# Attention with the ones beside the values: one full-width matmul for outputs and sums, in a two-layer decoder trunk on 8 cores

## The chip, the cores and the metric

The kernel runs on all eight cores of one Trainium2 chip. Each core computes two of the 16 sequences from end to end, and no core waits for another. The metric is the device time in microseconds (us) of the slowest core; the profile is one execution, read on its slowest core, core 2.

## The reference, cut to what matters

The model has two layers over x of 16 x 2048 x 1024. Layer 0 is a gated linear recurrence followed by a gated feed-forward with a short causal convolution ("ConvFFN"). Keys and values for two key/value heads of 64 are computed once from its result. Layer 1 is sliding-window attention over those keys and values, then a second ConvFFN. The part that the change touches:

```
scores = einsum('bnqhgd,bnkhd->bnhgqk', qb, kband) * scale      # blocks of 128 queries, 256 keys
m      = max(max(scores), sink)
p      = exp(scores - m)
denom  = sum(p, axis=-1) + exp(sink - m)
o      = einsum('bnhgqk,bnkhd->bnqhgd', p / denom, vband)        # 16 heads of 64, 8 for each key/value head
```

The kernel leaves the maximum out and forms exp(score), and divides the finished output by (sum of exp(score) + exp(sink)).

## The kernel before

A core walks its two sequences in four tiles of 512 positions. `schedule()` (line 200) writes one list of units, and each engine's program walks that same list, so that the order on every engine is the list's order, with semaphores between engines. The list has 17 slots. A slot pairs one "light" tile (recurrence or attention, the other sequence) with one ConvFFN tile: steps 0 to 23 carry the 24 up-projections (L734), steps 24 to 31 the eight down-projections, each in two halves of 12 matmuls (L749). Eight slots are attention slots.

`a_plan` (line 172) sets the attention units. The eight heads of query projections (L759) are done in the first steps. Then come eight **groups**: one block of 128 queries and half of the heads each. `halves` puts the score and exponential (`score`, `prob`) of groups 0 to 7 at steps 24, 25, 26, 27, 28, 29, 30 and 30.5, and the product with the values (`pv`, `normo`) of a group beside the scores of the next, that of group 7 at 31.5. So between two groups there are 24 down-projection matmuls, but only 12 between those of group 5 and group 6. After step 31 comes the output projection `oproj` (L826), whose first matmul waits for the last `normo` (L822 to 824).

A group is worked as follows. Scores: four matmuls of 64 rows by 128 columns (L792), one per key block and key/value head g. ScalarE takes the exponential of each to a tile pT (L1022), GpSimd masks it (L1344, L1347). In `pv` (L794 to 815) each pT, a job of 128 keys by 4 heads by 128 queries, meets the values: bank 6 + g has outputs in columns 0 to 255 and sums in columns 256 to 511, even heads on partitions 0 to 63 and odd heads on 64 to 127. That is four matmuls of 64 columns, two with the values (L810) and two with ones (L813), each streaming 256 columns. In the first block of a sequence a group has two jobs instead of four; 248 jobs in all. In `normo`, once for each g, ScalarE takes the logarithm of the sums plus the sink, one instruction for each of two heads (L1036), then exp(-x) (L1040), and VectorE multiplies outputs by it into attT (L1197), which also frees the bank for the next group's `pv`. Line 1039 waits for both logarithms.

`vproj` (L999) copies the values to `Vsb`, one buffer for each sequence and parity of the tile. GpSimd begins with a wait for the constants (L1203) and then casts weights.

Of the kernel before, what the change touches and what calls it, by code (L numbers as in the profile page):

```python
# [7 lines left out]
BF16 = mybir.dt.bfloat16  # L8
I32 = mybir.dt.int32
AF = mybir.ActivationFunctionType  # L10
# [293 lines left out]
def build_program():  # L304
# [56 lines left out]
    hal = buf("hal", [48, 2], F32)  # L361
    hal2 = buf("hal2", [48], F32)
    Kf = [[buf(f"Kf{s}{p}", [T], BF16) for p in range(2)] for s in range(NSEQ)]
    Vsb = [[buf(f"V{s}{p}", [NB, 128], BF16) for p in range(2)] for s in range(NSEQ)]

    wup_s = [buf(f"wup{i}", [KD, 2, 128], BF16) for i in range(3)]
    wd_s = [buf(f"wd{i}", [NPAIR // 2, 128], BF16) for i in range(NWD)]
# [136 lines left out]
    pt_free = semaphore("pt_free")  # L504
    rec_ln = semaphore("rec_ln")
    rec_full = semaphore("rec_full")

    def cw(j, i):
        return recc[:, j, i:i + 1]
# [126 lines left out]
    def tensor_program(pe):  # L636
# [25 lines left out]
        for u in order:  # L662
# [98 lines left out]
            elif kind == "vproj":  # L761
                w = light_weight(u, 0)
                bk = take(7, u)
                for blk in range(NB):
                    for k in range(KD):
                        i = pe.matmul(bk[:, blk * 128:(blk + 1) * 128], l_xn[:, k, blk * 128:(blk + 1) * 128], w[:, k, :],
                                      start=k == 0, stop=k == KD - 1)
                i.then_inc(bank_full[7])
            elif kind == "ms":
                _, s, t, n = u  # L770
                b = 7 if n < 3 or n % 2 else 6
                bk = take(b, u)
                pe.wait_ge(qsq_full, nth[("proj", s, t, n)] + 1)
                pe.matmul(bk, bones_bf, head_s[n % 5]["qsq"], start=True, stop=True).then_inc(bank_full[b])
            elif kind == "rot":
                _, s, t, n = u
                b = 6 if n % 2 == 0 else 7
                bk = take(b, u)
                qb, qn = bank_of[("proj", s, t, n)]
                pe.wait_ge(bank_free[qb], qn)  # L780
                pe.matmul(bk, rt_bf, head_s[n % 5]["qnb"], start=True, stop=True).then_inc(bank_full[b])
            elif kind == "score":
                _, s, t, n = u
                i_, hg, kbs = groups_of[t][n]
                if n == 0:
                    pe.wait_ge(rot_full, nth[("rot", s, t, KD)] + 1)
                for j in range(2 * len(kbs)):
                    kb, g = kbs[j // 2], j % 2
                    rows = slice(g * 64, (g + 1) * 64)
                    b = (4 if n == 0 else 2) + j  # L790
                    bk = take(b, u + (j,))
                    pe.matmul(bk, Kf[s][kb // NB % 2][rows, kb % NB * 128:(kb % NB + 1) * 128],  # L792
                              qrot[rows, 4 * hg:4 * hg + 4, i_ * 128:(i_ + 1) * 128], start=True, stop=True).then_inc(bank_full[b])
            elif kind == "pv":  # L794
                _, s, t, n = u
                i_, hg, kbs = groups_of[t][n]
                if n == 0:
                    vb, vn = bank_of[("vproj", s, t)]
                    pe.wait_ge(bank_free[vb], vn)
                for j in range(2 * len(kbs)):  # L800
                    kb, g = kbs[j // 2], j % 2
                    rows = slice(g * 64, (g + 1) * 64)
                    b = 6 + g
                    first, last = j < 2, j // 2 == len(kbs) - 1
                    if first:
                        take(b, ("normo", s, t, n, g))
                    pe.wait_ge(mask_full, job_no[(s, t, n, j)] + 1)
                    pT3 = p_s[j].rearrange("p (a b) -> p a b", a=4)
                    for par in range(2):
                        pe.matmul(ps[b][par * 64:(par + 1) * 64, 0:256], Vsb[s][kb // NB % 2][:, kb % NB, rows],  # L810
                                  pT3[:, par:4:2, :], start=first, stop=False, skip_group_check=True)
                    for par in range(2):
                        i = pe.matmul(ps[b][par * 64:(par + 1) * 64, 256:512], ones_bf[:, 0:64], pT3[:, par:4:2, :],  # L813
                                      start=False, stop=last, skip_group_check=True)
                    i.then_inc(bank_full[b] if last else pt_free)
            elif kind == "oproj":
                _, s, t, m = u
                w = light_weight(u, 0)
                b = light_bank()
                bk = take(b, u)  # L820
                if m == 0:
                    for g in range(2):  # L822
                        ob_, on_ = bank_of[("normo", s, t, len(groups_of[t]) - 1, g)]
                        pe.wait_ge(bank_free[ob_], on_)
                for c in range(KD):
                    i = pe.matmul(bk, w[:, c, :], attT[:, c, :], start=c == 0, stop=c == KD - 1)  # L826
                i.then_inc(bank_full[b])


    def scalar_program(act):  # L830
# [28 lines left out]
        for u in order:  # L859
# [135 lines left out]
            elif kind == "vproj":  # L995
                _, s, t = u
                b, n = bank_of[u]
                act.wait_ge(bank_full[b], n)
                act.activation(out=Vsb[s][t % 2], in_=ps[b].rearrange("p (a b) -> p a b", a=NB),  # L999
                               func=AF.Copy).then_inc(bank_free[b])  # L1000
            elif kind == "ms":
                _, s, t, n = u
# [20 lines left out]
            elif kind == "normo":  # L1023
# [7 lines left out]
                act.wait_ge(bank_full[b], nn)  # L1031
                if n_rec >= 2:
                    act.wait_ge(bank_free[b], nn - 1)
                for hh in range(2):
                    e = 4 * g + 2 * hg + hh
                    act.activation(out=rec[:, hh * 128:(hh + 1) * 128], in_=ps[b][:, 256 + hh * 128:384 + hh * 128], func=AF.Ln,  # L1036
                                   bias=sk[:, e:e + 1]).then_inc(rec_ln)
                n_rec += 1
                act.wait_ge(rec_ln, 2 * n_rec)
                act.activation(out=rec, in_=rec, func=AF.Exp, scale=-1.0).then_inc(rec_full)  # L1040


    def vector_program(dve):
# [25 lines left out]
        for u in order:  # L1069
# [119 lines left out]
            elif kind == "normo":  # L1189
                _, s, t, n, g = u  # L1190
                i_, hg, _ = groups_of[t][n]
                pr0 = 4 * g + 2 * hg
                b, n = bank_of[u]
                rec = rec_s[n_rec % 2]
                n_rec += 1
                dve.wait_ge(rec_full, n_rec)
                dve.tensor_tensor(out=attT[:, pr0:pr0 + 2, i_ * 128:(i_ + 1) * 128],  # L1197
                                  in0=ps[b][:, 0:256].rearrange("p (a b) -> p a b", a=2),
                                  in1=rec.rearrange("p (a b) -> p a b", a=2), op=ALU.mult).then_inc(bank_free[b])


    def gpsimd_program(pool):
        pool.wait_ge(const_in, 16 * N_CONST)  # L1203
        n_rh = n_fh = n_ls = n_fs = 0
        for u in order:
# [265 lines left out]
def prepare_shared(inp):  # L1471
# [62 lines left out]
    qn = np.asarray(inp["q_norm"][0], f)  # L1534
    kn = np.asarray(inp["k_norm"], f)
    o["qk_g"] = np.ascontiguousarray(np.stack([np.tile(qn, 2), np.tile(kn, 2)], 1))
    o["sinks_p"] = np.repeat(np.asarray(inp["sinks"][0], f).reshape(NH // 2, 2).T, 64, 0)
    ones = np.ones((128, 128), f)
    bones = np.zeros((128, 128), f)
    bones[:64, :64] = 1  # L1540
# [42 lines left out]
```

## Time and profile before

| | us |
|---|---|
| median of 3 runs | 3284.09 |
| lowest and highest run | 3280.87, 3739.11 |
| profiled execution, its own time | 3285.81 |
| its span on core 2 | 3284.1 |
| TensorE matmul busy | 3024.2 (92%) |
| VectorE, ScalarE, GpSimd busy | 2063.3 (63%), 1931.7 (59%), 1656.3 (50%) |
| spans of the eight cores | 3256.4 to 3284.1 |

The busy time of a line joins overlapping instructions, while the mean duration of one matmul includes its fill and drain; what a matmul costs in a stream is the distance between two starts. In a timeline a row may join neighbouring instructions (x2, x24), and gives the start of the first and the time to the end of the last.

### The profile page before, as it was taken

The page shows a single profiled execution, that of the slowest core. Times are in us where ns is not written, and L with a number is a line of the kernel's source. Part 1 is how long each engine was busy: PE and PEld are TensorE (multiplying, and loading weights), DVE is VectorE, ACT ScalarE, POOL GpSimd, SP SyncE. Part 2 cuts the span into 40 slices and gives each one's busy share as a digit, 9 for nine tenths or more (in the row PEclk, how much of TensorE's full clock was granted, in tenths as well). Part 3 has the DMA queues.
Part 4 walks back from the last instruction along what each step waited for, and adds up shares of the span by engine and source line. Part 5 has one row for each costly group of instructions (what it writes and reads, how often), then busy time and mean ns, then how long its engine had stood idle before and what let it go on. Part 6 is the DMA issues. An engine that isn't in the chain of part 4 may idle for free.

```text
span 3284.1 us, 55976 instructions; the slowest of 8 cores (3256.4 to 3284.1 us)
## 1 busy us (share of the span) xinstructions
PE 3024.2 (92%) x14299; PEld 1346.5 (41%) x14584; DVE 2063.3 (63%) x2868; ACT 1931.7 (59%) x3920; POOL 1656.3 (50%) x1823
## 2 busy tenths in 40 slices
PE   5498989978999999999999999999999999999999
PEld 1143334433444444444444444444444444444444
DVE  4487375662875857566585875747387684747564
ACT  3456366654672746666584674767666383767643
POOL 3849655575362554535264372535436174544532
PEclk9699999988999999999999999999999999999999
DMA  8489864897455444444445444444445445334434
GB/s 255 155 283 303 287 193 137 267 311 262 152 160 186 148 145 134 133 132 158 155 167 172 151 150 140 131 132 156 143 154 179 157 142 159 129 120 139 154 123 161
DMA packets 192243, 567.68 MB, mean 173 GB/s; under 512 B 22464, under 2 KB 32576, under 8 KB 185792
## 3 DMA queue, kind: packets, MB, share of 16 engines
q1 hardware_dynamic: 182720, 530.54, 50.6%
q10 hardware_dynamic: 9216, 33.56, 2.9%
q8 instruction: 131, 2.15, 0.3%
q14 instruction: 176, 1.44, 0.2%
HBM read 494.15 MB, written 69.86 MB: 172 GB/s over the span
## 4 chain that ended last, share of the span: by engine, by line
PE 61%; DVE 14%; issue 9%; DMA 6%; ACT 5%; POOL 5%; SPq 0%; DVEq 0%; ACTq 0%; POOLq 0%; another core or an unknown queue 0%
PE psum L734 28%; PE psum L749 17%; DVE acc L1096 4%; PE psum L699 4%; PE psum L718 3%; DVE agv L1139 3%; PE psum L759 3%; DVE fxn L1066 2%; PE psum L707 2%; DVE lxn L1064 1%; PE psum L826 1%; ACT L835 1%; PE psum L810 1%; ACT ra L945 1%; DMA w_up_b<-wup 1%
## 5 line engine op out<-in xcount | busy, mean ns | idle before, releaser
L734 PE MATMUL psum<-fxn,wup 128*128 128x512 bf16 x6029 | 1397.1, 385 | 89.1 <-DVE agv L1143 33.3
L734 PEld LDWEIGHTS psum<-fxn,wup 128*128 128x128 bf16 x6144 | 603.2, 99 | 854.4 <-issue 211.1
L966 ACT ACTIVATE agv<-psum,ffnc 128x512 f32<-128x512 f32 x768 | 588.7, 783 | 416.3 <-PE psum L734 336.6
L749 PE MATMUL psum<-actb,wd 128*128 128x512 bf16 x2995 | 675.1, 380 | 10.6 <-POOL wd L1226 2.4
L1139 DVE SCALAR_TENSOR_TENSOR agv<-psum,ffnc,agv 128x511 f32<-128x511 f32 x768 | 570.7, 743 | 152.3 <-ACT tails_f L970 137.9
L1143 DVE SCALAR_TENSOR_TENSOR agv<-psum,ffnc,agv 128x510 f32<-128x510 f32 x768 | 574.8, 748 | 81.9 <-DVE agv L1139 2.7
L1323 POOL TENSOR_TENSOR actb<-agv 128x512 bf16<-128x512 f32 x384 | 503.5, 1326 | 128.3 <-ACT agv L981 80.2
L749 PEld LDWEIGHTS psum<-actb,wd 128*128 128x128 bf16 x3072 | 294.9, 98 | 367.9 <-issue 26.6
L1058 DVE TENSOR_TENSOR h<-psum,h 128x512 f32<-128x512 f32 x256 | 173.6, 688 | 424.8 <-PE psum L749 283.3
L1309 POOL TENSOR_TENSOR agv<-agv,hal 128x4 f32<-128x4 f32 x288 | 67.7, 235 | 724.7 <-DVE agv L1139 708.9
L981 ACT ACTIVATE agv<-agv 128x512 f32<-128x512 f32 x384 | 229.6, 627 | 33.8 <-POOL agv L1309 29.7
L1197 DVE TENSOR_TENSOR attT<-psum,rec 128x256 bf16<-128x256 f32 x128 | 54.4, 425 | 285.1 <-ACT rec L1040 285.1
L699 PE MATMUL psum<-lxn,lw 128*128 128x512 bf16 x696 | 173.7, 392 | 24.6 <-DMA lw<-w_gate_b 11.3
L1022 ACT ACTIVATE pT<-psum 128x512 bf16<-128x512 f32 x248 | 129.3, 601 | 100.8 <-PE psum L813 100.7
L903 ACT ACTIVATE fsq<-h 128x512 bf16<-128x512 f32 x128 | 77.7, 627 | 184.8 <-DVE h L1058 142.5
L718 PE MATMUL psum<-xo,lw 128*128 128x512 bf16 x685 | 160.5, 386 | 25.3 <-POOL xo L1291 18.4
L691 PE MATMUL psum<-lxn,lw 128*128 128x512 bf16 x696 | 167.3, 390 | 12.7 <-DVE xo L1100 8.8
L835 ACT ACT_TABLE_LOAD x115 | 147.5, 1283 | 10.0 <-DMA sk<-sinks_p 6.2
L1096 DVE SCALAR_TENSOR_TENSOR acc<-psum,recc,acc 128x511 f32<-128x511 f32 (+1 forms) x176 | 131.1, 745 | 31.9 <-ACT tails_r L918 22.7
L759 PE MATMUL psum<-lxn,lw 128*128 128x512 bf16 x552 | 134.5, 383 | 16.3 <-DVE h L1058 8.1
L1285 POOL TENSOR_TENSOR tu<-tu,s 128x512 f32<-128x512 f32 x88 | 131.2, 1514 | 13.1 <-ACT s L955 13.1
L915 ACT ACTIVATE acc<-psum,recc 128x512 f32<-128x512 f32 x88 | 68.5, 779 | 116.0 <-DVE xo L1107 78.8
(113 smaller groups left out, 3455.4 us busy)
## 6 DMA issues: line engine op xcount, KB each, us to landing
wup<-w_up_b SPq DMA_DIRECT2D x336, 512.0 KB, 3.7
wd<-w_down_b SPq DMA_DIRECT2D x224, 384.0 KB, 3.5
stage<-w_up SPq DMA_DIRECT2D x48, 1024.0 KB, 9.6
w_up_b<-wup SPq DMA_DIRECT2D x48, 512.0 KB, 10.7
stage<-w_down SPq DMA_DIRECT2D x32, 768.0 KB, 9.6
lw<-w_in_b SPq DMA_DIRECT2D x77, 256.0 KB, 3.3
lw<-w_gate_b SPq DMA_DIRECT2D x77, 256.0 KB, 4.2
lw<-w_out_b SPq DMA_DIRECT2D x56, 352.0 KB, 6.6
```

The source lines that it names most:

```text
L699: i = pe.matmul(bk, w[:, k, :], l_xn[:, k, :], start=k == 0, stop=k == KD - 1)
L718: i = pe.matmul(bk, w[:, k, :], xo[:, k, :], start=k == 0, stop=k == NJ - 1)
L734: i = pe.matmul(bk, w[:, k, g, :], f_xn[:, k, :], start=k == 0, stop=k == KD - 1)
L749: i = pe.matmul(ps[b], wd_s[n % NWD][:, k % (NPAIR // 2), :], actb[:, k, :], start=k == 0, stop=k == NPAIR - 1)
L759: i = pe.matmul(bk, w[:, k, :], l_xn[:, k, :], start=k == 0, stop=k == KD - 1)
L835: act.preload_act_table_set(name)
L966: act.activation(out=acc[:, g, :], in_=ps[b], func=AF.Identity, bias=ffnc[:, l, ch, 3:4], scale=ffnc[:, l, ch, 2:3]).then_inc(facc_full)
L981: act.activation(out=ag, in_=ag, func=AF.Gelu_apprx_tanh).then_inc(gelu_full)
L1096: dve.scalar_tensor_tensor(out=acc[:, 1 + i:T], in0=bk[:, 0:T - 1 - i], scalar=cw(j, 2 - i), in1=acc[:, 1 + i:T], op0=ALU.mult, op1=ALU.ad ...
L1139: dve.scalar_tensor_tensor(out=acc[:, g, 1:T], in0=ps[b][:, 0:T - 1], scalar=ffnc[:, l, ch, 1:2], in1=acc[:, g, 1:T], op0=ALU.mult, op1=AL ...
L1143: dve.scalar_tensor_tensor(out=acc[:, g, 2:T], in0=ps[b][:, 0:T - 2], scalar=ffnc[:, l, ch, 0:1], in1=acc[:, g, 2:T], op0=ALU.mult, op1=AL ...
L1323: pool.tensor_tensor(out=actb[:, c, :], in0=acc[:, 0, :], in1=acc[:, 1, :], op=ALU.mult).then_inc(actb_full)
```

## The change

A value buffer now holds, for each key block, five pieces of 64 columns: ones, values of head 0, ones, values of head 1, ones. The ones are written once by GpSimd at its very start. A stationary operand of 128 neighbouring columns is then either [values, ones] or [ones, values]. A job is two matmuls of 128 columns: the even heads go to columns 0 to 255 of the bank and have outputs on partitions 0 to 63 and sums on 64 to 127; the odd heads go to columns 256 to 511, the other way round. ScalarE takes four logarithms of 64 partitions each instead of two of 128, reading one half of the partitions and writing the other; VectorE multiplies in two halves of 64 partitions. The bank is free after the second; a new semaphore says that the first is done, and the output projection waits for both. The sinks' layout is turned round to match. The diff below has, in this order, the buffer, `pv` and `oproj` of TensorE, `vproj` and `normo` of ScalarE, `normo` of VectorE, GpSimd's start and the sinks.

```
-    Vsb = [[buf(f"V{s}{p}", [NB, 128], BF16) for p in range(2)] for s in range(NSEQ)]
+    Vsb = [[buf(f"V{s}{p}", [NB, 5, 64], BF16) for p in range(2)] for s in range(NSEQ)]
...
                     for par in range(2):
-                        pe.matmul(ps[b][par * 64:(par + 1) * 64, 0:256], Vsb[s][kb // NB % 2][:, kb % NB, rows],
-                                  pT3[:, par:4:2, :], start=first, stop=False, skip_group_check=True)
-                    for par in range(2):
-                        i = pe.matmul(ps[b][par * 64:(par + 1) * 64, 256:512], ones_bf[:, 0:64], pT3[:, par:4:2, :],
-                                      start=False, stop=last, skip_group_check=True)
+                        left = 2 * g + 1 - par
+                        i = pe.matmul(ps[b][:, par * 256:(par + 1) * 256], Vsb[s][kb // NB % 2][:, kb % NB, left:left + 2, :],
+                                      pT3[:, par:4:2, :], start=first and par == 0, stop=last, skip_group_check=True)
...
-                        ob_, on_ = bank_of[("normo", s, t, len(groups_of[t]) - 1, g)]
+                        last = ("normo", s, t, len(groups_of[t]) - 1, g)
+                        ob_, on_ = bank_of[last]
                         pe.wait_ge(bank_free[ob_], on_)
+                        pe.wait_ge(att_half, nth[last] + 1)
...
-                act.activation(out=Vsb[s][t % 2], in_=ps[b].rearrange("p (a b) -> p a b", a=NB),
+                if nth[u] == 0:
+                    act.wait_ge(ones_set, 2 * NSEQ)
+                act.activation(out=Vsb[s][t % 2][:, :, 1:4:2, :], in_=ps[b].rearrange("p (a g b) -> p a g b", a=NB, g=2),
                                func=AF.Copy).then_inc(bank_free[b])
...
-                for hh in range(2):
-                    e = 4 * g + 2 * hg + hh
-                    act.activation(out=rec[:, hh * 128:(hh + 1) * 128], in_=ps[b][:, 256 + hh * 128:384 + hh * 128], func=AF.Ln,
-                                   bias=sk[:, e:e + 1]).then_inc(rec_ln)
+                for par in range(2):
+                    own, other = slice(par * 64, par * 64 + 64), slice(64 - par * 64, 128 - par * 64)
+                    for hh in range(2):
+                        e = 4 * g + 2 * hg + hh
+                        first = par * 256 + hh * 128
+                        act.activation(out=rec[own, hh * 128:(hh + 1) * 128], in_=ps[b][other, first:first + 128], func=AF.Ln,
+                                       bias=sk[other, e:e + 1]).then_inc(rec_ln)
                 n_rec += 1
-                act.wait_ge(rec_ln, 2 * n_rec)
+                act.wait_ge(rec_ln, 4 * n_rec)
...
-                dve.tensor_tensor(out=attT[:, pr0:pr0 + 2, i_ * 128:(i_ + 1) * 128],
-                                  in0=ps[b][:, 0:256].rearrange("p (a b) -> p a b", a=2),
-                                  in1=rec.rearrange("p (a b) -> p a b", a=2), op=ALU.mult).then_inc(bank_free[b])
+                for par in range(2):
+                    own = slice(par * 64, par * 64 + 64)
+                    dve.tensor_tensor(out=attT[own, pr0:pr0 + 2, i_ * 128:(i_ + 1) * 128],
+                                      in0=ps[b][own, par * 256:(par + 1) * 256].rearrange("p (a b) -> p a b", a=2),
+                                      in1=rec[own].rearrange("p (a b) -> p a b", a=2),
+                                      op=ALU.mult).then_inc(att_half if par == 0 else bank_free[b])
...
+        for s in range(NSEQ):
+            for p in range(2):
+                pool.memset(Vsb[s][p][:, :, 0:5:2, :], 1.0).then_inc(ones_set)
         pool.wait_ge(const_in, 16 * N_CONST)
...
-    o["sinks_p"] = np.repeat(np.asarray(inp["sinks"][0], f).reshape(NH // 2, 2).T, 64, 0)
+    o["sinks_p"] = np.repeat(np.asarray(inp["sinks"][0], f).reshape(NH // 2, 2).T[::-1], 64, 0)
```

## Rows read from the trace of the kernel before

**Rows 1.** The page: busy time of the engines.

```profile
PE 3024.2 (92%) x14299; PEld 1346.5 (41%) x14584; DVE 2063.3 (63%) x2868; ACT 1931.7 (59%) x3920; POOL 1656.3 (50%) x1823
```

**Rows 2.** The chain of waits that ended last, share of the span by engine.

```profile
PE 61%; DVE 14%; issue 9%; DMA 6%; ACT 5%; POOL 5%; SPq 0%; DVEq 0%; ACTq 0%; POOLq 0%; another core or an unknown queue 0%
```

**Rows 3.** Groups by line and shape: xcount | busy us, mean ns | idle before.

```profile
L810 PE MATMUL psum<-pT,V 128*64 128x256 bf16 x496 | 61.3, 279 | 7.5 <-DVE attT L1197 4.0 <-POOL pT L1344 1.4 <-POOL pT L1347 0.9
L1036 ACT ACTIVATE rec<-psum,sk 128x128 f32<-128x128 f32 x256 | 80.3, 372 | 21.4 <-PE psum L813 21.4
L813 PE MATMUL psum<-pT,cmat_s 128*64 128x256 bf16 x496 | 60.0, 272 | 0.0
L1197 DVE TENSOR_TENSOR attT<-psum,rec 128x256 bf16<-128x256 f32 x128 | 54.4, 425 | 285.1 <-ACT rec L1040 285.1
L766 PEld LDWEIGHTS psum<-lw,lxn 128*128 128x128 bf16 x256 | 14.9, 98 | 1.8
```

**Rows 4.** Timeline of TensorE, value projection: start, us, engine line, xcount.

```profile
2966.23 1.95 PE L766 MATMUL psum<-lw,lxn 128*128 128x128 bf16 x32
2968.01 3.62 PE L759 MATMUL psum<-lxn,lw 128*128 128x512 bf16 x15
```

**Rows 5.** Timeline of TensorE, one group of the last attention slot.

```profile
3086.90 0.61 PE L792 MATMUL psum<-qrot,Kf 64*128 64x512 bf16 x4
3087.44 0.30 PE L810 MATMUL psum<-pT,V 128*64 128x256 bf16 x2
3087.57 0.28 PE L813 MATMUL psum<-pT,cmat_s 128*64 128x256 bf16 x2
...
3088.23 0.28 PE L813 MATMUL psum<-pT,cmat_s 128*64 128x256 bf16 x2
3088.43 5.35 PE L749 MATMUL psum<-actb,wd 128*128 128x512 bf16 x23
3093.72 0.60 PE L792 MATMUL psum<-qrot,Kf 64*128 64x512 bf16 x4
```

**Rows 6.** Timeline of ScalarE, an evenly spaced group, last slot.

```profile
3101.64 2.06 ACT L1022 ACTIVATE pT<-psum 128x512 bf16<-128x512 f32 x4 [2.71 <-PE psum L813]
```

**Rows 7.** Timeline of ScalarE, slot before it, with squares of layer 0 in it.

```profile
2932.93 2.06 ACT L1022 ACTIVATE pT<-psum 128x512 bf16<-128x512 f32 x4 [1.91 <-PE psum L813]
```

**Rows 8.** Timeline of TensorE, products of groups 5, 6 and 7.

```profile
3119.14 0.30 PE L810 MATMUL psum<-pT,V 128*64 128x256 bf16 x2
...
3120.16 0.30 PE L810 MATMUL psum<-pT,V 128*64 128x256 bf16 x2 [0.61 <-DVE attT L1197]
3126.22 0.30 PE L810 MATMUL psum<-pT,V 128*64 128x256 bf16 x2
...
3130.06 5.12 PE L826 MATMUL psum<-attT,lw 128*128 128x512 bf16 x22
```

**Rows 9.** Timeline of ScalarE between them: group 5's second half.

```profile
3118.27 0.61 ACT L1036 ACTIVATE rec<-psum,sk 128x128 f32<-128x128 f32 x2
3118.97 0.42 ACT L1040 ACTIVATE rec<-rec 128x256 f32<-128x256 f32 x1
```

**Rows 10.** Timeline of VectorE there.

```profile
3119.49 0.42 DVE L1197 TENSOR_TENSOR attT<-psum,rec 128x256 bf16<-128x256 f32 x1 [0.60 <-ACT rec L1040]
...
3124.45 0.42 DVE L1197 TENSOR_TENSOR attT<-psum,rec 128x256 bf16<-128x256 f32 x1 [0.60 <-ACT rec L1040]
3124.79 0.68 DVE L1058 TENSOR_TENSOR h<-psum,h 128x512 f32<-128x512 f32 x1
...
3129.49 0.42 DVE L1197 TENSOR_TENSOR attT<-psum,rec 128x256 bf16<-128x256 f32 x1 [0.60 <-ACT rec L1040]
```

**Rows 11.** Timeline of VectorE, end of the fourth attention slot.

```profile
1590.54 0.42 DVE L1197 TENSOR_TENSOR attT<-psum,rec 128x256 bf16<-128x256 f32 x1 [0.60 <-ACT rec L1040]
```

**Rows 12.** Timeline of TensorE there.

```profile
1591.53 4.70 PE L826 MATMUL psum<-attT,lw 128*128 128x512 bf16 x20
```

**Rows 13.** Timeline of GpSimd, start of the program.

```profile
12.24 1.04 POOL L1226 CAST lw<-stage 128x1024 bf16<-128x1024 f32 x1 [11.55 <-DMA stage<-w_in]
```

More of the change, by code:

```diff
@@ L506, in build_program @@
     rec_full = semaphore("rec_full")
+    att_half = semaphore("att_half")
+    ones_set = semaphore("ones_set")
     def cw(j, i):
@@ L801, in tensor_program @@
                     kb, g = kbs[j // 2], j % 2
-                    rows = slice(g * 64, (g + 1) * 64)
                     b = 6 + g
```

## The prediction

> **What bounds the kernel now.** I read the busy times first: TensorE works in 92% of the span, the next engine in 63% [rows 1]. Then the chain of waits: it runs through TensorE for 61%, through VectorE for 14% and through ScalarE for 5% [rows 2]. So a matmul saved is worth its length nearly everywhere, while work added to ScalarE or VectorE costs only where TensorE waits for it. The groups by line say which matmuls the change touches: 496 with the values and 496 with ones, busy 61.3 and 60.0 us [rows 3]. The reader should not take half of that for the gain; the timeline says what a job really costs.
>
> **TensorE: two matmuls for four.** In a group of four jobs the 16 matmuls start in pairs, 0.11 us from pair to pair (3087.57, then six steps to 3088.23) [rows 5]. The 61.3 us busy on 496 matmuls are the same figure, 124 ns each with their fill, although one alone lasts 279 ns [rows 3]. Two matmuls of 64 columns on the two halves of the array thus run side by side: a pair costs what one stream of 256 columns costs. After the change a job is two streams of 256 columns, before it was two pairs: 8 x 0.11 us for a group either way. The gain from the halved count is nothing.
>
> Can the full-width matmul keep 0.11 us? Its load of 128 columns takes 98 ns [rows 3] and must lie behind a stream of 0.11 us. The value projection has this load before every stream of 128 columns, and 32 of them take 2968.01 - 2966.23 = 1.78 us, 56 ns each [rows 4]. The load is hidden even there, so at twice the stream it is hidden too. Bounds: nothing, and 98 ns fully exposed; I take nothing, the nearest row.
>
> What does change is the edge. From the first pair to the next L749 a group takes 3088.43 - 3087.44 = 0.99 us [rows 5]; eight streams at 0.11 are 0.87. The last pair stands 0.20 us before L749 where its stream is 0.11: 0.09 us are lost on leaving the half-width form. The first pair takes 0.13, the switch from the 64-row scores, which stays. So 0.10 us a group goes away (bounds 0 and 0.12). The Trainium skill says the same, TensorEngine Tiling (Array Packing), Key Properties: a change of tiling mode drains the engine; the trace agrees, with 0.09 us.
>
> There are 64 groups. In a group where TensorE later waits for ScalarE's chain the saving only lengthens that wait: this is so for groups 5 and 7 of each slot (below). Gain: 6 x 8 x 0.10 = **4.8 us**.
>
> **ScalarE and VectorE: one `normo`.** Two logarithms of 128x128 become four of 64x128. A row of two lasts 0.61 us [rows 9] and one alone lasts some 0.36 (mean 0.372 with those that wait [rows 3]), so the second starts 0.25 after the first. Duration follows the elements along a partition (128: 0.36, 256: 0.42 [rows 9], 512: four in 2.06 [rows 6]); no ScalarE row has fewer than 128 partitions. Bounds for the two added ones: nothing (half the partitions at half the price) and 2 x 0.36 = 0.72; I take 2 x 0.25 = **0.50 us**, full price at the observed spacing. Reading one half of the partitions and writing the other isn't shown by the trace; it lies within the same bounds.
>
> The Trainium skill, ScalarE: Activation LUTs, What ACT_TABLE_LOAD costs, gives an instruction with a pointer bias about 280 ns + 0.833 ns an element and an overlap of 93 ns with the next; by that the two would cost an estimated 2 x 0.29 = 0.59 us. The trace shows 0.25 for one, and the sum keeps it.
>
> VectorE's multiply of 128x256 (0.425 [rows 3]) becomes two of 64x256. The next independent instruction starts 0.34 us after one (3124.45, 3124.79) [rows 10]; the second half ends **0.34 us** later (bounds 0 and 0.43). The Trainium skill, VectorE: DVE Perf Modes, The TRN2 errata — SBUF-src ops pay a fixed extra latency per instruction, speaks against the change in the same way: a fixed latency is paid by each instruction, so many small tiles pay it often. These rows bear it out.
>
> ScalarE does the two `normo` of a group one after the other, so the second result of a group comes 2 x 0.50 + 0.34 = **1.34 us** later. In all 128 `normo` add 64 us on ScalarE and 44 us on VectorE. The question is where this is on the path.
>
> **Evenly spaced groups** (0 to 5, 24 L749 between them). ScalarE has 2.71 us idle before the next exponentials [rows 6], and 1.91 us where the squares of layer 0 are in between [rows 7]; 1.0 us more leaves 0.9 or more. The attT of a group is wanted 6.8 us after the last. Cost nothing. If that cover were gone, it would be up to 1.34 us for each.
>
> **Group 6.** It has only 12 L749 between its predecessor's product and its own. Today TensorE starts it at 3119.14, does one job and waits 0.61 us for group 5's second multiply (3119.49 to 3119.91), going on at 3120.16 [rows 8 to 10]. That is bound by ScalarE's string already: all 1.34 us come on top. 8 x 1.34 = **10.7 us**.
>
> **Group 7.** Group 6's second multiply starts at 3124.45 [rows 10]; both it and everything else move with group 6's delay, and it gets 1.0 us later, its second half ending at 3124.45 + 1.0 + 0.34 + 0.43 = 3126.22. To that come 0.15 to 0.25 us to the matmul, as at 3119.91 to 3120.16. Group 7's second job is due at 3126.22 + 0.22 - 0.10 = 3126.34 [rows 8]. It just fails: 0.1 us for each slot, **0.8 us**.
>
> **Output projection.** It starts at 3130.06, 0.15 us after the last multiply ends (3129.49 + 0.42) [rows 8, 10]: it is late by that multiply already, and the 1.34 us come in full. So it is in four of the eight slots. In the fourth slot 0.57 us lie between (1590.54 + 0.42 to 1591.53 [rows 11, 12]), a slack of 0.4; the other three lie between, so I take 0.3 for these four. 4 x 1.34 + 4 x 1.04 = **9.5 us**. The two added waits for the first halves are met by then. In VectorE's queue the residual adds of the output projection stand behind the multiply, but they wait for matmuls which are later anyway.
>
> **Nothing for the rest.** `vproj`'s copy keeps its size. GpSimd's four fills of 768 elements come before its first cast, at 12.24 us after 11.55 us idle [rows 13]; even at that cast's 1.04 us for 1024 elements they are 4.2 us. The ScalarE wait for them is met 400 us before.
>
> **Sum.** 10.7 + 0.8 + 9.5 - 4.8 = +16.2 us. In the first two attention slots TensorE also waits for casts and weight loads, and there I let half of the 5 us be absorbed: **+13 us**. The profiled execution of 3285.81 (span 3284.1, 1.7 around it) would come to 3299, the median of 3284.09 to **3297 us**.
>
> **Rivals.**
> - *Forecast* (chance 0.68): ScalarE's string lengthens two stretches in each attention slot; 3286 to 3311.
> - *Not slower* (0.17): an instruction of 64 partitions costs clearly less than one of 128, so the two added logarithms add little. The place is the same, groups 5 to 6 and the output projection. With x us added for one `normo` and nothing from VectorE the loss is 16 x 2x - 1.2; it meets the 4.8 us of gain and the 2.5 us absorbed when x is 0.27, about half of what I took. At x = 0 it is 3284 - 5 = 3279 us. For it: no row shows fewer partitions. Against: the rows follow elements along a partition and a fixed part.
> - *Group 7 becomes a real wait* (0.12): the logarithms cost their whole 0.36 us each and the multiply its 0.43: 2 x 0.72 + 0.43 = 1.87 us at group 6 and at the output projection, and the 0.5 us more make group 7 wait 0.6. 8 x (1.87 + 0.6 + 1.87) - 1.2 - 4.8 = +29: 3313 us. Against: the spacing of 0.25 us.
> - *The load shows* (0.03): 98 ns for each of 496 matmuls add 49 us: 3346 us. Against: rows 4. The change then does not do what it says, one pass for two.
>
> **Range and chances.** The range holds the forecast's own spread and the nearer parts of both neighbours, 3279 to 3314; below it are runs scattered by some 3 us about the not-slower case, above it the exposed load. A measurement of this kernel can tell about 2% from no change, that is 66 us, and every case but a worse form of the last stays inside. Faster by over 2%: 0.01, within: 0.97, slower: 0.02.
>
> **What would show it.** In the changed profile a group of four jobs should take 0.89 us from first matmul to L749, with starts 0.11 apart. Four logarithms in a row should take 1.1 us, two multiplies start 0.34 apart. TensorE's wait inside group 6 should be some 2 us, and its start of the output projection 0.15 us after the last multiply in all slots. I would be wrong if the logarithms of 64 partitions came closer than 0.25 us, if a group took more than 1.0 us, or if the lost 1.3 us at the projections came back in a wait that shortened later.

## The result, and the profile after

The changed kernel takes **3336.48 us** (median of 4 runs), the kernel before 3282.48 beside it. The ratio is **1.0166**, with an interval of 1.0151 to 1.0181: 54 us slower. The forecast was 3297 us in a range up to 3314, so the direction was right and the size was short by a factor of four. The profiled execution took 3329.27 us, 43.5 more than the one profiled before; its slowest core is core 7. Ratios here compare undisturbed runs only: now and then, whatever the kernel, the cores of one die or of both have a lower granted clock and the time is some per cent longer, and such a run does not count.

The page after: span, busy times, and the chain's shares by engine (those before are [rows 1, 2]).

```profile
span 3327.7 us, 55674 instructions; the slowest of 8 cores (3312.8 to 3327.7 us)
...
PE 3046.9 (92%) x14088; PEld 1345.4 (40%) x14088; DVE 2115.5 (64%) x2996; ACT 2023.1 (61%) x4176; POOL 1655.3 (50%) x1827
...
PE 58%; DVE 14%; issue 9%; ACT 8%; DMA 6%; POOL 4%; SPq 0%; DVEq 0%; ACTq 0%; POOLq 0%
```

TensorE is as busy as before and its share of the chain is smaller; ScalarE's rose from 5% to 8%. The groups of the changed lines after, to lay beside [rows 3]: xcount | busy us, mean ns | idle before, and what ended it.

```profile
L1042 ACT ACTIVATE rec<-psum,sk 64x128 f32<-64x128 f32 x512 | 157.9, 356 | 22.2 <-PE psum L812 16.0
...
L827 PE MATMUL psum<-attT,lw 128*128 128x512 bf16 x512 | 120.6, 394 | 21.3 <-DVE attT L1205 16.5 <-DVE h L1064 3.3 <-POOL lw L1238 1.3
L1205 DVE TENSOR_TENSOR attT<-psum,rec 64x256 bf16<-64x256 f32 x256 | 108.1, 422 | 323.1 <-ACT rec L1046 319.1
L812 PE MATMUL psum<-pT,V 128*128 128x256 bf16 x496 | 75.8, 278 | 33.6 <-DVE attT L1205 30.4 <-POOL pT L1356 1.2 <-issue 0.2
```

The reader sees three things. A logarithm or a multiply of 64 partitions lasts what one of 128 did (356 against 372 ns, 422 against 425). TensorE's product with the values waits 30.4 us for VectorE's multiply, where it waited 4.0. The output projection waits 16.5 us for it. These two waits of TensorE have grown by 26.4 and 16.5 us, together 42.9 us, while the span of the slowest core grew by 43.6.

How they come about is seen in the last slot. Timeline of TensorE after (start, us, what, and the idle time before it):

```profile
3148.51 1.31 PE L812 MATMUL psum<-pT,V 128*128 128x256 bf16 x8
3149.66 5.34 PE L751 MATMUL psum<-actb,wd 128*128 128x512 bf16 x24
...
3159.27 0.60 PE L794 MATMUL psum<-qrot,Kf 64*128 64x512 bf16 x4
3161.11 0.38 PE L812 MATMUL psum<-pT,V 128*128 128x256 bf16 x2 [1.23 <-DVE attT L1205]
3162.90 0.81 PE L812 MATMUL psum<-pT,V 128*128 128x256 bf16 x6 [1.41 <-DVE attT L1205]
3163.55 5.34 PE L751 MATMUL psum<-actb,wd 128*128 128x512 bf16 x24
3168.73 0.38 PE L812 MATMUL psum<-pT,V 128*128 128x256 bf16 x2
3169.82 0.88 PE L812 MATMUL psum<-pT,V 128*128 128x256 bf16 x6 [0.71 <-DVE attT L1205]
3170.53 2.75 PE L751 MATMUL psum<-actb,wd 128*128 128x512 bf16 x12
3175.42 9.87 PE L827 MATMUL psum<-attT,lw 128*128 128x512 bf16 x45 [2.13 <-DVE attT L1205]
```

Against [rows 8]: group 6 (3161.11) had one wait of 0.61 us and has two of 1.23 and 1.41; group 7 (3168.73) had none and has 0.71; the output projection waits 2.13 us. And group 5, evenly spaced, takes 3149.66 - 3148.51 = 1.15 us where a group took 0.99 [rows 5]. ScalarE's timeline in the same stretch:

```profile
3156.02 2.06 ACT L1025 ACTIVATE pT<-psum 128x512 bf16<-128x512 f32 x4 [1.32 <-PE psum L812]
3158.11 1.26 ACT L1042 ACTIVATE rec<-psum,sk 64x128 f32<-64x128 f32 x4
3159.46 0.42 ACT L1046 ACTIVATE rec<-rec 128x256 f32<-128x256 f32 x1
3159.90 1.26 ACT L1042 ACTIVATE rec<-psum,sk 64x128 f32<-64x128 f32 x4
3161.25 0.42 ACT L1046 ACTIVATE rec<-rec 128x256 f32<-128x256 f32 x1
```

The last multiply of that group, on VectorE:

```profile
3161.77 0.88 DVE L1205 TENSOR_TENSOR attT<-psum,rec 64x256 bf16<-64x256 f32 x2 [0.92 <-ACT rec L1046]
```

One `normo` is now 3159.90 - 3158.11 = 1.79 us of ScalarE. Before, a group's first `normo` took 1.06 us (median of 64 on core 2): 0.74 from the first logarithm to the exponential and 0.32 to the next logarithm. In the second the 0.74 are 0.70 [rows 9]. So 0.73 us are added to the first `normo`, and 0.65 to the second up to its exponential (1.35 in place of 0.70). With the 0.45 us by which the second half multiply comes later, the **string** of a group, from its first logarithm to the end of its last multiply, is 1.83 us longer: 4.54 us (3161.77 + 0.88 - 3158.11) where the median before is 2.71. The single starts tell where the time sits; each number is a median over core 2's trace, from one start to the next:

```
                     logarithms               to exp   exp to next logarithm   multiply to multiply
before               0.25                     0.45     0.32                    (one only)
after                0.27  0.38  0.27         0.44     0.44                    0.45
```

Next, the sum over the eight attention slots, from the scores of group 1 (beside which the product of group 0 stands) to the output projection, worked out from the starts of TensorE's matmuls, mean of the eight cores in the two profiled executions:

```
us                                        before   after   difference
groups 0 to 5 and the matmuls between      305.1   314.0    +8.8
group 6, its scores and waits               23.4    38.6   +15.2
24 down-projections after group 6           39.9    45.2    +5.3
group 7                                     10.6    12.0    +1.4
from group 7 to the output projection       23.9    39.7   +15.8
all (of unrounded numbers)                 403.0   449.5   +46.5
```

The mean span grew by 48.1 us, so nothing notable was lost or won elsewhere. The third line is no wait: it is the clock. The granted clock of TensorE in that stretch, core 7, in the fifth and the sixth slot (us, PE busy, PEclk, DMA share, GB/s):

```profile
2194.50:2201.20 6.70, 6.70 (x26) 0.75 0.01 2
2385.30:2390.20 4.90, 4.90 (x25) 1.00 0.00 0
```

In the fifth slot the clock was at 1.2 GHz for half of the stretch, right behind the two waits; in the sixth it stayed at 2.4 GHz. On core 7 this befell four slots of eight. On all cores 33 of the 64 such stretches lasted over 5.2 us, where before it was one of 64.

### The profile page after: what moved, and what is told of

It is laid out like the page before. It is cut to its first block, busy times and chain, and to the rows that moved or that the text cites. A ratio compares the mean times of both kernels' runs of the same rounds, so it can differ in the third digit from the quotient of the medians.

```text
span 3327.7 us, 55674 instructions; the slowest of 8 cores (3312.8 to 3327.7 us)
## 1 busy us (share of the span) xinstructions
PE 3046.9 (92%) x14088; PEld 1345.4 (40%) x14088; DVE 2115.5 (64%) x2996; ACT 2023.1 (61%) x4176; POOL 1655.3 (50%) x1827
## 4 chain that ended last, share of the span: by engine, by line
PE 58%; DVE 14%; issue 9%; ACT 8%; DMA 6%; POOL 4%; SPq 0%; DVEq 0%; ACTq 0%; POOLq 0%
PE psum L736 27%; PE psum L751 15%; PE psum L701 4%; DVE acc L1102 3%; PE psum L720 3%; DVE agv L1145 3%; PE psum L761 3%; ACT rec L1042 2%; DVE fxn L1072 2%; PE psum L709 2%; PE psum L812 2%; DVE lxn L1070 1%; PE psum L827 1%; DMA w_up_b<-wup 1%; ACT L836 1%
## 5 line engine op out<-in xcount | busy, mean ns | idle before, releaser
L751 PE MATMUL psum<-actb,wd 128*128 128x512 bf16 x3072 | 687.1, 382 | 5.2 <-POOL wd L1238 2.8
L1205 DVE TENSOR_TENSOR attT<-psum,rec 64x256 bf16<-64x256 f32 x256 | 108.1, 422 | 323.1 <-ACT rec L1046 319.1
L1042 ACT ACTIVATE rec<-psum,sk 64x128 f32<-64x128 f32 x512 | 157.9, 356 | 22.2 <-PE psum L812 16.0
```

Source lines behind the costliest of these rows:

```text
L751: i = pe.matmul(ps[b], wd_s[n % NWD][:, k % (NPAIR // 2), :], actb[:, k, :], start=k == 0, stop=k == NPAIR - 1)
L1042: act.activation(out=rec[own, hh * 128:(hh + 1) * 128], in_=ps[b][other, first:first + 128], func=AF.Ln, bias=sk[other, e:e + 1]).then_inc ...
```

## The experiments

Two theories were set against each other. **Theory 1**: TensorE's part is neutral or a small gain, and the loss comes from the longer string of ScalarE and VectorE instructions between one product and the next that needs its bank. **Theory 2**: full-width matmuls themselves cost TensorE more than the pairs did. All times are against runs of the kernel before on the same chip. "Stretches" is the last line of the table above, against 403.0.

**TensorE's part alone.**

```
-                        pe.matmul(ps[b][par * 64:(par + 1) * 64, 0:256], Vsb[s][kb // NB % 2][:, kb % NB, rows], ...
-                        i = pe.matmul(ps[b][par * 64:(par + 1) * 64, 256:512], ones_bf[:, 0:64], ...
+                    for par, st in ((0, Vsb[s][kb // NB % 2][:, kb % NB, :]), (1, ones_bf)):
+                        i = pe.matmul(ps[b][:, par * 256:(par + 1) * 256], st, pT3[:, par:4:2, :], ...
```

> TensorE's part alone, on the kernel before: each job is two matmuls of 128 columns (values of both key/value heads for the even heads' half of the bank, ones for the odd heads' half), ScalarE and VectorE as before; the odd heads' outputs and the even heads' sums are left out, so the result is not the reference's. Theory 1 (the loss comes from ScalarE's and VectorE's longer string): no change or 1 to 4 us faster, with 0.95 us for a group of four jobs. Theory 2 (full-width matmuls cost TensorE more than the pairs did): slower, by 20 us or more of the 54.

Measured: ratio **0.9984** (0.9973 to 0.9994), stretches -7.5 us. Timeline of TensorE in a group of four jobs:

```profile
3097.61 0.28 PE L810 MATMUL psum<-pT,V 128*128 128x256 bf16 x1
3097.72 0.27 PE L810 MATMUL psum<-pT,cmat_s 128*128 128x256 bf16 x1
...
3098.38 0.27 PE L810 MATMUL psum<-pT,cmat_s 128*128 128x256 bf16 x1
3098.49 5.34 PE L749 MATMUL psum<-actb,wd 128*128 128x512 bf16 x24
```

Single matmuls of 128 columns start 0.11 us apart, as the pairs of 64 did, and the group takes 3098.49 - 3097.61 = 0.88 us in place of 0.99. Theory 2 falls: this part is a gain of 5 us (the interval allows 2 to 9).

**ScalarE's part alone**, and the same without crossing the halves.

```
+                for par in range(2):
+                    own = slice(par * 64, par * 64 + 64)
+                    other = slice(64 - par * 64, 128 - par * 64)        # second kernel: other = own
+                    for hh in range(2):
+                        act.activation(out=rec[own, hh * 128:(hh + 1) * 128], in_=ps[b][other, 256 + hh * 128:384 + hh * 128],
+                                       func=AF.Ln, bias=sk[other, e:e + 1]).then_inc(rec_ln)
```

> ScalarE's part alone, on the kernel before: four logarithms of 64x128, each reading one half of the partitions and writing the other, in place of two of 128x128; matmuls and multiplies as before. It reads the sums of the other parity of heads, so the result is not the reference's. Theory 1: one normo gets 0.73 us longer, as in the changed kernel's trace (1.79 us from one normo's first logarithm to the next one's, where it was 1.06), so 1.46 us come on top at group 6 and at the output projection of each of 8 slots: 8 x 2.8 = 22 us, and more if TensorE's clock falls in the longer wait. Prediction's price of 0.50 us: 16 us. Theory 2: under 10 us.

> As the kernel with ScalarE's part alone, but each logarithm reads and writes the same half of the partitions. If crossing the halves costs, this comes near the kernel with four logarithms of all partitions (+21 us). If it is the change of half from one instruction to the next that costs, the spacing in the trace is 0.27, 0.38, 0.27 us, and 0.44 to the exponential and after it, as in the changed kernel, and the time is the same as with crossing: +35 us.

Measured: **1.0108** (1.0086 to 1.013) with crossing and **1.0100** (1.0076 to 1.0124) without, stretches +31.3 and +28.5 us. The distances are the same in both, 0.27, 0.38, 0.27 and 0.44. Reading one half and writing the other costs nothing that can be measured. The string of a group is 1.38 us longer (median), and the stretches show 13.5 us more at group 6, 10.3 on the way to the projection and 5.8 from the clock. I had put 22 us and more if the clock fell; with crossing it was 35.

**Four logarithms of all partitions**, two of them to a spare tile.

```
-                for hh in range(2):
+                for to, hh in ((rec, 0), (rec, 1), (spare, 0), (spare, 1)):
```

> Four logarithms of 128x128 for each normo where the kernel before has two: the two added ones write to a spare tile that nobody reads. No instruction of half the partitions. If the count of instructions sets the price, at the spacing of 0.25 us that the prediction used, a normo gets 0.50 us longer: +16 us (1.00 us at group 6, 0.8 to 1.0 us at the output projection, 8 slots). If every added logarithm costs the full 0.37 us whatever its partitions, it is as slow as the kernel with the four half ones.

Measured: **1.0063** (1.0042 to 1.0085), some 20 us; stretches +19.9: group 6 +8.6, projection +7.4, and 3.8 from the clock. Timeline of ScalarE:

```profile
3130.46 0.65 ACT L1037 ACTIVATE rec<-psum,sk 128x128 f32<-128x128 f32 x2
3130.96 0.67 ACT L1037 ACTIVATE spare<-psum,sk 128x128 f32<-128x128 f32 x2
3131.72 0.42 ACT L1041 ACTIVATE rec<-rec 128x256 f32<-128x256 f32 x1
3132.04 0.61 ACT L1037 ACTIVATE rec<-psum,sk 128x128 f32<-128x128 f32 x2
```

Two logarithms take 0.50 us here, and a `normo` 3132.04 - 3130.46 = 1.58, which is 0.52 more than the 1.06 before. This is the price that the prediction had used. With as many instructions the half ones take 1.79: the other 0.21 us come from the halves.

**The halves alternating.** In the kernel without crossing the two loops change places.

```
-                for par in range(2):
-                    for hh in range(2):
+                for hh in range(2):
+                    for par in range(2):
```

> As the kernel whose half logarithms read and write the same half, but taken in the order lower, upper, lower, upper half, so that the half changes at each of the three steps instead of at one. If a change of the partitions from one ScalarE instruction to the next takes away the overlap with the one before, all three distances are 0.38 us (they were 0.27, 0.38, 0.27), a normo gets 0.2 us longer and the kernel 8 x 2 x 2 x 0.2 = 6 us slower than with the halves in order, 1.012 of the kernel before. If it is the two heads, the bias or the columns that set the wider distance: 0.27, 0.38, 0.27 again or the mirror of it, and 1.010.

Measured: only two runs count, 3331.56 and 3339.52, against 3276.74 to 3282.4, so some 1.017 (too few for an interval); stretches +48.6. Timeline of ScalarE:

```profile
3168.88 1.52 ACT L1039 ACTIVATE rec<-psum,sk 64x128 f32<-64x128 f32 x4
3170.49 0.42 ACT L1043 ACTIVATE rec<-rec 128x256 f32<-128x256 f32 x1
3170.93 1.53 ACT L1039 ACTIVATE rec<-psum,sk 64x128 f32<-64x128 f32 x4
```

All three distances are 0.39 us, and a `normo` takes 2.05. So it is the **change of partitions between neighbouring instructions** that takes away the overlap: the order alone was changed, and the number of instructions and their size were not. The distances were foreseen; the time was not. I expected 6 us more than in order, and it was some 20: in the stretches groups 0 to 5 have 9.4 us more than in order, group 6 has 3.4, group 7 has 1.8, the projection 4.3 and the clock 1.0. The string is 1.91 us longer than before, and it had passed the point at which the evenly spaced groups wait.

**VectorE's part alone.**

```
+                for par in range(2):
+                    own = slice(par * 64, par * 64 + 64)
+                    dve.tensor_tensor(out=attT[own, ...], in0=ps[b][own, 0:256]..., in1=rec[own]..., op=ALU.mult)
```

> VectorE's part alone, on the kernel before: the multiply of 128x256 becomes two of 64x256, with the added semaphore and the output projection waiting for both. Theory 1: the second half ends 0.45 us later (the changed kernel's trace has 0.45 between their starts, where independent instructions of 128 partitions stood 0.34 apart): 0.45 us at group 6 and some 0.3 us at the output projection, 6 to 7 us. Prediction's 0.34: 5 us. If VectorE were the part that matters most: over 20 us.

Measured: **1.0019** (1.0006 to 1.0032), stretches +6.3 us: as theory 1 said, with 0.45 us between the starts of the two halves.

**ScalarE's and VectorE's parts together**, the matmuls as before.

> ScalarE's and VectorE's parts together (four half logarithms reading the other half, two half multiplies), the matmuls as before; sums of the other parity of heads are read, so the result is not the reference's. If the two parts add up, 35 + 6 = 41 us over the kernel before. Theory 1 says more: together they make the string 1.9 us longer, which uses up the slack of 1.8 us that an evenly spaced group has (its last multiply ended 1.8 us before the product that needs the bank), so evenly spaced groups wait too: 50 to 60 us, all of the loss. Theory 2 (TensorE's new form is worse once the string is long): under 42 us.

Measured: **1.0167** (1.0144 to 1.019), stretches +50.4 us. This is the whole loss without the change on TensorE, and more than the sum of the two parts, 31.3 + 6.3. Timeline of TensorE, an evenly spaced group:

```profile
3154.12 0.30 PE L811 MATMUL psum<-pT,V 128*64 128x256 bf16 x2
3154.25 0.28 PE L814 MATMUL psum<-pT,cmat_s 128*64 128x256 bf16 x2
3154.74 0.30 PE L811 MATMUL psum<-pT,V 128*64 128x256 bf16 x2 [0.21 <-DVE attT L1205]
```

Groups 0 to 5 have +11.2 us here, and only +1.1 and -0.3 with one part alone. The wait of 0.21 us says why: either part fits into the slack of an evenly spaced group, both do not.

**Even spacing** of the products, on the changed kernel and on the kernel before.

```
-    halves = [NPAIR + h / 2 for h in (0, 2, 4, 6, 8, 10, 12, 13, 15)]
+    halves = [NPAIR + h / 2 for h in (-2, 1, 3, 5, 7, 9, 11, 13, 15)]
```

> The changed kernel with group 0's scores and exponentials moved from step 24 to step 23, and the eight products at 24.5, 25.5, ... 31.5, so that 24 down-projection matmuls lie between any two products and none is at half the distance. Theory 1: the waits of group 6 (16 us on core 2) and the half clock behind them (7 us) go away, the output projection's 16 us stay; two more table loads on ScalarE in each slot cost less than 5 us: 18 to 25 us faster than the changed kernel, 1.008 to 1.011 of the kernel before. If group 6's wait only moves to the next product: no change, 1.016.

> The kernel before with the same even spacing of the eight products. Its group 6 waits 1.0 us in each slot, which goes away: 8 us, less some 2 to 4 us for two more table loads in each slot: 3 to 8 us faster, 0.998. If the table loads fall on the way of the last up-projections: as much slower.

Measured: **1.0123** (1.01 to 1.0146) for the changed kernel so spaced, 14 us better than unspaced, where 18 to 25 were expected. TensorE's product waits 10.2 us for the multiply in place of 30.4, the output projection 16.4 as ever, and the clock holds. The kernel before loses by it: only one run counts, 3296.07 against 3274.05 to 3279.24. So my 3 to 8 us of gain were wrong. Its page has 131 table loads in place of 115, and TensorE waits 12.7 us for VectorE ahead of the scores, where it did not wait before. My reading, which no run tests, is that the first scores now want a bank that an up-projection still holds. Laid side by side, both even, the change costs 24.9 us in the stretches (457.2 against 432.3) and not 46.5. The difference of 21.6 us is about what the table above has for group 6 and the clock behind it, 15.2 + 5.3.

**Matmuls in group 6's waits.**

```
+                if n == 6:
+                    nx = next(v for v in order[where[u]:] if v[0] == "down0")
+                    fill = take(nx[4] % 2, ("down",) + nx[1:])
...
+                        for _ in range(FILL if n == 6 else 0):
+                            pe.matmul(fill, ones_bf, l_xn[:, 0, :], start=True, stop=True)
```

> The changed kernel with twelve matmuls of 512 columns that nobody reads, put into group 6's two waits (six ahead of each wait for a bank, 1.3 us each time, written to the bank that the next down-projection starts anew). The waits themselves stay. If the granted clock falls because TensorE is idle there, it now stays at full speed and the 24 down-projection matmuls between groups 6 and 7 take 5.2 us in every slot, where on the eight cores they took 45.2 us in the mean over eight slots in the changed kernel and 39.9 in the kernel before: 5 to 6 us faster than the changed kernel. If the waits are shorter than the fill in some slots, it costs up to 0.5 us in each. If the clock falls for another reason: no change or slower.

Measured: **1.0154** (1.0139 to 1.017), against 1.0166 without. The clock's windows on core 3, all eight of this form (two shown):

```profile
2191.70:2196.70 5.00, 5.00 (x26) 1.00 0.00 0
2380.70:2385.60 4.90, 4.90 (x25) 1.00 0.00 0
```

The 24 down-projections after group 6 take 39.7 us on the mean core, the 39.9 of the kernel before, and none of the 64 stretches lasts over 5.2 us. So it is TensorE's idle time that lets the clock fall. But group 7 now takes 15.6 us in place of 12.0, because its bank is free no earlier. The stretches gain 3.7 us, and the intervals of the two ratios overlap, so that a gain of time isn't shown.

**The two `normo` of a group interleaved** on ScalarE: all logarithms first, then both exponentials; on the kernel before and on the changed kernel.

```
+                for v in range(2):                       # changed kernel: for par, then for v
+                    for hh in range(2):
+                        act.activation(out=rec_s[v]..., func=AF.Ln, ...).then_inc(rec_ln)
+                for v in range(2):
+                    act.activation(out=rec_s[v], in_=rec_s[v], func=AF.Exp, scale=-1.0).then_inc(rec_full)
```

> The kernel before with the two halves of a group's normo interleaved on ScalarE: four logarithms, then both exponentials, so that an exponential no longer waits for the logarithm right ahead of it. If ScalarE's string sets group 6's wait of 1.0 us, as theory 1 says, the string of 2.18 us gets 0.4 us shorter and with it that wait in each slot, and the output projection starts up to 0.2 us earlier in four slots: 3 to 5 us faster, 0.999. If the string does not matter: no change.

> The changed kernel with the two halves interleaved on ScalarE: the four logarithms of one half of the partitions for both banks, the four of the other, then both exponentials. One change of half where there were three (with the exponentials), and one wait for a logarithm's end where there were two. Theory 1: the string of 3.6 us for a group gets some 0.5 us shorter; as evenly spaced groups are only just late, they stop waiting: 8 x 2 x 0.5 = 8 us, 5 or more from the evenly spaced groups and the clock: 13 to 20 us faster than the changed kernel, about 1.011 of the kernel before. If only the count of instructions counts: no change, 1.016.

Measured on the kernel before: **0.9998** (0.9988 to 1.0008), stretches -4.2 us. Group 6's wait shrank from 0.61 to 0.45 us in the timeline and by 0.4 us a slot in all, as expected, but a gain of time isn't shown.

Measured on the changed kernel: **1.0174** (1.0153 to 1.0194), no gain; the stretches are 4.8 us longer than the changed kernel's. ScalarE's timeline, then VectorE's:

```profile
3154.92 2.27 ACT L1043 ACTIVATE rec<-psum,sk 64x128 f32<-64x128 f32 x8
3157.21 0.72 ACT L1048 ACTIVATE rec<-rec 128x256 f32<-128x256 f32 x2
```

```profile
3157.73 1.78 DVE L1207 TENSOR_TENSOR attT<-psum,rec 64x256 bf16<-64x256 f32 x4 [4.47 <-ACT rec L1048]
```

ScalarE did get 0.5 us shorter: from the first logarithm to the end of the last exponential it is 3157.93 - 3154.92 = 3.01 us, where it was 3161.67 - 3158.11 = 3.56. But now both results come at once, and VectorE's four half multiplies stand in a row for 1.78 us; from the first logarithm to the last multiply it is 4.59 us where it was 4.54. I had looked at one engine of the string and forgotten the other.

## Why the prediction was wrong

**TensorE: no gain from the halved count, 0.10 us a group from the edge** - right. The part alone brought 5 us (4.8 forecast), the group 0.88 us. The pairs of 64 columns had run side by side. In the changed kernel that gain is eaten by the waits.

**ScalarE, 0.50 us for one `normo`** - the step that failed first. It took the distance of 0.25 us between two logarithms, both of 128 partitions, for the price of any added one. With halves the distances are 0.27, 0.38 and 0.27, and 0.44 on the way from the exponential to the next logarithm, together 0.73 us for the first `normo` of a group, just outside the bounds of 0 and 0.72, and 0.65 for the second. The experiment with four whole logarithms shows that 0.50 was right for instructions that all use the same partitions (0.52 measured).

**VectorE, 0.34 us** - same error, 0.45 measured: the 0.34 stood between a multiply and a residual add, both of 128 partitions. The string of a group is 1.83 us longer, 1.34 forecast.

**Group 6 and the output projection, 10.7 and 9.5 us** - the right two places, and each binds in full: 8 x 1.83 = 14.6 each, against 15.2 and 15.8 measured. The slack of 0.3 us that I left in four slots was there in only two of them: from group 7 to the projection the fourth and the sixth slot lost 1.65 us, the other six 2.06 to 2.17. The excess over 1.83 is in part that the projection now starts 0.25 us after the last multiply, and not 0.15. **Group 7, 0.8 us** - small as forecast, 1.4 measured.

**Evenly spaced groups, "cost nothing"** - wrong, and the dearest step: +8.8 us where TensorE's gain of 4.8 should have shown. I compared ScalarE's idle time of 1.91 to 2.71 us with its 1.0 us of new work, and then gave attT a deadline 6.8 us away. The deadline is nearer: ScalarE begins a group's `normo` only behind the next group's exponentials, and the bank is wanted by that next group's product. In the last slot before, these are a group's second multiply and the next product, whose second job wants the bank:

```profile
3105.85 0.42 DVE L1197 TENSOR_TENSOR attT<-psum,rec 128x256 bf16<-128x256 f32 x1 [0.60 <-ACT rec L1040]
3108.03 0.28 PE L813 MATMUL psum<-pT,cmat_s 128*64 128x256 bf16 x2
3108.13 0.28 PE L810 MATMUL psum<-pT,V 128*64 128x256 bf16 x2
```

The multiply ended at 3106.27 and the bank was wanted at 3108.13, 1.86 us later. About 0.25 of these lie between a multiply's end and the matmul that it releases, as at 3119.91 to 3120.16, which leaves 1.6 us of slack against 1.83 of added string. The estimated wait is 0.2 us, and the combined experiment shows 0.21; there the evenly spaced groups lose 11.2 us, with one part alone about nothing.

**The clock** - not foreseen, +5.3 us. Two waits of 1.2 to 1.4 us behind one another let it fall to 1.2 GHz in some slots; in the kernel before it fell there in one slot of eight on core 7 and in none on the other cores. The experiment with matmuls in the waits shows that the idle time is the cause; why one slot falls and the next, with waits as long, does not, stays open.

**3 us absorbed in the first slots** - not seen: the stretches grew by 46.5 us and the mean span by 48.1.

Laid against the forecast's 16.2 us, the stretches' 46.5 are 30.3 more: 13.6 of them are the evenly spaced groups (8.8 lost, 4.8 not gained), 6.3 the projection, 5.3 the clock, 4.5 group 6 and 0.6 group 7.

**The rivals.** "Group 7 becomes a real wait" had nearly the right string, 1.87 us, by full prices that the trace does not show (its 0.36 and 0.43 are 0.27 to 0.44 and 0.45), and with 3313 us still fell short of 3336: it left out the even groups and the clock. "Not slower" fell because half the partitions cost the full price: 356 ns for 64x128, 372 for 128x128. "The load shows" fell: the starts are 0.11 us apart. The Trainium skill, TensorEngine Tiling (Array Packing), Key Properties, has the drain at a change of tiling mode; the experiment on TensorE alone bears it out, 0.11 us of 0.99 a group. The Trainium skill, ScalarE: Activation LUTs, What ACT_TABLE_LOAD costs, has back-to-back instructions overlapping by some 93 ns; the trace here shows the overlap with one condition: neighbours of the same partitions stand 0.25 us apart, and of other partitions 0.38.

What stays open: the 7 us between the profiled execution (3329) and the changed kernel's median (3336), for which no trace was taken.

## What to carry to other kernels

Two half-width matmuls on the two halves of the array already cost one pass here (starts 0.11 us apart either way); joining them saved instructions and 0.11 us a group, not a pass. Splitting work by partitions costs the engines that read the result a full instruction for each part (356 against 372 ns, 422 against 425), so before giving TensorE a denser layout, count the readers' instructions. For a string that frees a buffer, measure the slack from its end to the wait that wants the buffer, with everything queued ahead of it, and not from the engine's idle time; near that threshold separate costs of 31 and 6 us became 50.

## What the hardware showed that I had not expected

- ScalarE and VectorE lose overlap with the instruction ahead when the partitions change. ScalarE: 0.25 us between logarithms of the same partitions, 0.38 at a change; exponential to logarithm 0.32 with 128 partitions on both, 0.44 when the logarithm has 64 (the logarithm ahead of that exponential had read the other half, so these runs do not tell which of the two sets it). VectorE: 0.34 us from a multiply to the independent residual add behind it, both of 128 partitions, 0.45 between multiplies of different halves.
- Reading partitions 64 to 127 and writing 0 to 63 cost ScalarE nothing (1.0108 against 1.0100, intervals overlapping).
- Idle stretches of TensorE of 1.2 to 1.4 us, two in a row with 0.3 us of work between them, were followed by 1.2 GHz in some slots, four of eight on core 7, and by a clock that stayed at 2.4 GHz in the others.
